# A two-layer decoder trunk in fp32: the order of work at the sublayer boundaries, the engine of the level differences, and where squares are added

## The chip, the cores and the metric

The kernel runs on one core of one Trainium2 chip. The metric is the device time of one execution in microseconds, from the first to the last instruction on that core and what lies around them. Five engines work side by side, each through its own list of instructions, and wait for each other with semaphores: TensorE (PE, matrix products), VectorE (DVE), ScalarE (ACT), GpSimd (POOL) and SyncE (SP), which issues nearly all of the transfers.

## The reference

A sequence of 512 tokens of width 1024 goes through two layers. Each layer has three sublayers: a SwiGLU feed-forward, a token mixer of three branches, and a second feed-forward. Every sublayer is wrapped in the same way, with shift, scale and gate computed from a conditioning vector c:

```
h = rms_norm(x, g_pre) * (1 + scale) + shift
x = x + res_w * gate * rms_norm(fn(h), g_post)
```

fn is `(silu(a) * b) @ w_out` with a, b the halves of `h @ w_in` and an inner width of 2816, or the mixer: one product with w_in, a gated linear recurrence with 6 heads (HGRN2), stick-breaking attention with 6 heads and dilated window attention with 12, each multiplied by its branch matrix and a sigmoid gate, summed and multiplied by w_out. All is fp32.

## The kernel before, in words

**Layout.** Activations lie turned: 128 features on the partitions, 8 such tiles (k or j) by 512 tokens. Most phases treat the tokens in two halves of 256. X is the residual stream, U and HH + HL the normed input.

**Products.** Every large product is made of three: a weight group in RAW (128 by 2048) is split into a rounded high half (ACT, `high(g)`, line 1164) and the low rest (DVE, `low(g)`, line 1562), and PE forms high x high, high x low and low x high (`three`, lines 769 to 771). RAW has two buffers, WH and WL have two, and for four groups around each boundary a second pair, WXH and WXL, stands in memory that the feed-forward's GL holds for its tiles 0 to 15. `beside(g)` (line 440) says which groups use it: before, the first two of the next stage. `free(g)` (line 444) says which earlier group must be used up before `high(g)`. SP's `load(g)` waits for the low half of group g - 2.

**Stages.** A layer is: first feed-forward in (22 groups, two tiles an iteration i, u = 0 or 1), its output product (11 groups, `rows_product`), boundary, mixer items (each one weight group, with the branches' work spread over eight slots k an item), merge of the branches (4 groups), output product (4 groups), boundary, second feed-forward, boundary. Everything is written out in order for each engine; nothing is planned at run time.

**The boundary** (lines 1218 to 1257 on ACT, 1530 to 1550 on DVE). `rows_product` ends with its last two groups column by column. ACT squares the outputs y, DVE adds the squares of two tiles (`pair_add`), PE sums over the partitions with a matrix of ones (`pair_sums`, line 779), ACT forms the root (`root_y`), DVE adds the gated, normed y to X (`residual`, lines 1494 and 1498). ACT squares the new X (`square_x`), PE sums these squares (`x_sum`, line 786, two tiles an instruction pair), `root_x`, and then for each tile DVE scales (U), ACT rounds (HH, `input_high`), DVE subtracts (HL). `first_pair` then multiplies the first two groups of the next stage, half by half.

**The modulation's columns** are computed beside the feed-forward in: SP loads four pieces of 256 KB per (i, u) right after the next weights, `ada_pieces` (lines 1602 to 1614) multiplies and adds them on DVE into one of two AACC buffers, `ada(i)` (line 827) on PE sums over the partitions with eight-record bursts of one-column products (line 832), and `ada_columns` copies four columns from PSUM to MOD. There are n = 11 such chunks in each layer's first feed-forward, 7 in the second of layer 0 and 2 in that of layer 1.

**A head of the recurrence** has seven levels. Each takes a difference of logarithms (POOL, `a_diff`, line 1968), two exponentials (ACT), two products KL and QL (DVE, lines 1737 and 1739), four small matmuls (PE, line 973) and a masked copy back (DVE, line 1721).

Of the kernel before, what the change touches and what calls it, by code (L numbers as in the profile page):

```python
# [11 lines left out]
ALU = mybir.AluOpType  # L12
# [3 lines left out]
P = 128  # L16
D = 1024
SEQ = 512
# [198 lines left out]
def body(nc, ctx, t, out):  # L217
# [165 lines left out]
    z_done, x_done, x_sq = (sig(n) for n in ("z_done", "x_done", "x_sq"))  # L383
# [56 lines left out]
    def beside(g):  # L440

        return g % NG in (G_MIX, G_MIX + 1, G_FFN2, G_FFN2 + 1) or (g % NG < 2 and now[0] + g // NG > 0)

    def free(g):

        if beside(g):
            back = max((e for e in ROW_ENDS if e <= g), default=0) - 3
        else:
            back = g - (4 if beside(g - 2) else 2)
        if back >= 0:  # L450
            return used(back)
        now[0] -= 1
        last = used(back + NG)
        now[0] += 1
        return last
# [197 lines left out]
    with nc.Block() as block:  # L653
# [112 lines left out]
            def _(pe):  # L766
# [28 lines left out]
                def first_pair(p, g0, done):  # L795
# [4 lines left out]
                    for half in range(2):  # L800
# [4 lines left out]
                        for n, (k, u, i) in enumerate(order):  # L805
# [6 lines left out]
                            if not half and p and (u, i) == (1, 1) and k >= KT // 2:  # L812
                                x_sum(p, 1, k - KT // 2)

                def ffn_in(p, f, g0):
# [11 lines left out]
                    def ada(i):  # L827

                        pe.wait_ge(ada_part, at(ada_part, i * KT + (ADA_BEFORE[f] + 2) * KT))
                        pe.wait_ge(ada_out, at(ada_out, ADA_BEFORE[f] + i))  # L830
                        for q in range(4):
                            mm = pe.matmul(PS[:, 4, q:q + 1], AACC[i % 2][:, q * P:(q + 1) * P], ones[:, 0:1],  # L832
# [4 lines left out]
                    for i in range(1, FI // 2):  # L837
                        for u in range(2):
# [8 lines left out]
                def rows_product(g0, n, rh, rl, ready, b, bank_free=None):  # L847


                    def column(i, j, half):  # L850
                        wh = WH[(g0 + i) % 2][:, :].rearrange("p (k c) -> p k c", k=2)
                        wl = WL[(g0 + i) % 2][:, :].rearrange("p (k c) -> p k c", k=2)
# [43 lines left out]
                def ffn_out(f, g0, b):  # L896
# [4 lines left out]
                    def bank_free(half, j):  # L901
                        if half and j == 0:
# [226 lines left out]

                def merged(i):  # L1130
                    if i == 0:
                        pe.wait_ge(br_mul, at(br_mul, KT))
# [6 lines left out]
                for l in range(DEPTH):  # L1139
# [9 lines left out]
                    rows_product(G_WO, 4, lambda k: HH[:, k, :], lambda k: HL[:, k, :], merged, 3 * l + 1)  # L1149
# [7 lines left out]
            def _(act):  # L1157
# [68 lines left out]
                def boundary(b, g):  # L1226
# [11 lines left out]
                    for q in range(4):  # L1238
# [224 lines left out]
            def _(dve):  # L1463
# [35 lines left out]

                def input_scaled(p, half, j):  # L1500
# [27 lines left out]
                def boundary(b, g):  # L1528
# [19 lines left out]
                    inputs(b + 1, 0, lambda q: residual(b, 1, q))  # L1548
# [483 lines left out]
```

## Time and profile before

| | us |
|---|---|
| median of 3 runs | 3120.86 (3119.76 to 3122.25) |
| the profiled execution | 3121.1 |
| its span | 3119.3 |
| PE busy | 2929.9 |
| DVE busy | 1541.3 |
| ACT busy | 1005.0 |
| POOL busy | 193.1 |

The mean granted TensorE clock is 0.975 of full speed. The page names each group of instructions by line, engine, result and operands. The idle time before a group is put down to what released it, and only PE's idle time is near the sum of what the span holds beyond its work.

### The profile page before, as it was taken

How to read it: one execution, taken by the hardware profiler on the slowest of the kernel's cores; microseconds unless marked ns; L12 is line 12 of the kernel's file. 1: busy time of each engine (PE TensorE's matmuls, PEld its weight loads, DVE VectorE, ACT ScalarE, POOL GpSimd, SP SyncE). 2: the span in 40 equal slices, each digit the busy share in tenths (PEclk: the TensorE clock that was granted, in tenths of full speed). 3: DMA queues.
4: the chain of work that ended last, by engine and by line, in shares of the span. 5: the costliest groups of instructions: out<-in, count | busy, mean ns of one | idle time of the engine just before them, and what ended most of it. 6: DMA issues, size and time to landing. Idle time of an engine off the chain costs nothing.

```text
span 3119.3 us, 40607 instructions
## 1 busy us (share of the span) xinstructions
PE 2929.9 (94%) x16999; PEld 2558.1 (82%) x16999; DVE 1541.3 (49%) x2236; ACT 1005.0 (32%) x1455; POOL 193.1 (6%) x188
## 2 busy tenths in 40 slices
PE   6999898989999988999989989899899999899998
PEld 5888897777788788889988879877777887888897
DVE  5555236777344446542255552477753554453323
ACT  3322124444422323222242221354443232332212
POOL 1000001221100020000000000021211002000000
PEclk7999999999999999999999999999999999999999
DMA  6555331222112233542226542222111232343321
GB/s 238 176 189 189 109 96 61 61 62 68 41 55 82 81 127 104 189 135 95 97 88 195 186 167 89 88 62 75 51 52 41 68 95 81 109 122 95 102 89 55
DMA packets 358854, 324.53 MB, mean 104 GB/s; under 512 B 12300, under 2 KB 305552, under 8 KB 357776
## 3 DMA queue, kind: packets, MB, share of 16 engines
q1 hardware_dynamic: 357136, 319.77, 32.4%
q8 instruction: 135, 2.21, 0.3%
q10 hardware_dynamic: 1536, 2.16, 0.2%
q14 instruction: 47, 0.39, 0.0%
HBM read 313.43 MB, written 6.29 MB: 102 GB/s over the span
## 4 chain that ended last, share of the span: by engine, by line
PE 85%; DVE 7%; ACT 3%; issue 2%; POOL 0%; ACTq 0%; DVEq 0%; POOLq 0%
PE PS L769 25%; PE PS L771 24%; PE PS L770 24%; PE PS L973 2%; PE PS L786 2%; DVE WL L1573 1%; PE PS L1048 1%; PE PS L1010 1%; PE PS L1070 1%; PE PS L1034 1%; PE PS L1025 1%; PE PS L1022 1%; PE PS L832 1%; ACT WH L1164 1%; PE PS L779 1%
## 5 line engine op out<-in xcount | busy, mean ns | idle before, releaser
L769 PE MATMUL PS<-HH,WH 128*128 128x512 f32 (+1 forms) x2512 | 974.3, 388 | 27.3 <-DVE WL L1562 10.3
L771 PE MATMUL PS<-HH,WL 128*128 128x512 f32 (+1 forms) x2512 | 948.7, 378 | 0.0
L770 PE MATMUL PS<-HL,WH 128*128 128x512 f32 (+1 forms) x2512 | 946.9, 377 | 0.0
L1562 DVE TENSOR_TENSOR WL<-RAW,WH 128x2048 fp32r<-128x2048 f32 x142 | 325.5, 2292 | 515.5 <-ACT WH L1164 515.5
L769 PEld LDWEIGHTS PS<-HH,WH 128*128 128x128 f32 x2512 | 475.7, 189 | 116.7 <-DVE WL L1573 13.7
L771 PEld LDWEIGHTS PS<-HH,WL 128*128 128x128 f32 x2512 | 475.0, 189 | 88.7
L770 PEld LDWEIGHTS PS<-HL,WH 128*128 128x128 f32 x2512 | 476.1, 190 | 82.0 <-issue 2.9
L1164 ACT ACTIVATE WH<-RAW 128x2048 fp32r<-128x2048 f32 x142 | 271.8, 1914 | 792.6 <-PE PS L771 792.6
L769 PE MATMUL PS<-GH,WH 128*128 128x256 f32 x1408 | 405.0, 288 | 18.2 <-DVE WL L1562 17.5
L771 PE MATMUL PS<-GH,WL 128*128 128x256 f32 x1408 | 403.7, 287 | 0.0
L770 PE MATMUL PS<-GL,WH 128*128 128x256 f32 x1408 | 403.3, 286 | 0.0
L769 PEld LDWEIGHTS PS<-GH,WH 128*128 128x128 f32 x1408 | 272.1, 193 | 19.6 <-DVE WL L1562 18.4
L771 PEld LDWEIGHTS PS<-GH,WL 128*128 128x128 f32 x1408 | 271.3, 193 | 0.0
L770 PEld LDWEIGHTS PS<-GL,WH 128*128 128x128 f32 x1408 | 270.9, 192 | 0.4
L1573 DVE TENSOR_TENSOR WL<-RAW,WH 128x512 fp32r<-128x512 f32 (+1 forms) x264 | 173.4, 685 | 145.0 <-ACT WH L1173 144.5
L1597 DVE TENSOR_TENSOR SB<-SB,PS 128x512 f32<-128x512 f32 x88 | 60.5, 687 | 336.2 <-PE PS L771 336.2
L1613 DVE SCALAR_TENSOR_TENSOR AACC<-AW,CC,AACC 128x512 f32<-128x512 f32 x217 | 162.9, 751 | 20.8 <-DVE AACC L1613 0.9
L1173 ACT ACTIVATE WH<-RAW 128x512 fp32r<-128x512 f32 (+1 forms) x264 | 145.9, 601 | 82.9 <-PE PS L771 53.1
L1272 ACT ACTIVATE SB<-PS 128x512 f32<-128x512 f32 x88 | 52.7, 599 | 266.0 <-PE PS L771 261.0
L769 PE MATMUL PS<-HH,WXH 128*128 128x256 f32 x320 | 98.5, 308 | 23.4 <-DVE HL L1512 23.4
L1968 POOL TENSOR_TENSOR AD<-AB 128x512 f32<-128x512 f32 x84 | 97.1, 1173 | 184.0 <-ACT AE L1326 103.9
L973 PEld LDWEIGHTS PS<-QL,KL 128*64 128x64 f32 (+6 forms) x672 | 76.0, 177 | 38.2 <-DVE QL L1739 29.1
(225 smaller groups left out, 3470.3 us busy)
## 6 DMA issues: line engine op xcount, KB each, us to landing
RAW<-in_ffn_w_in SPq DMA_DIRECT2D x176, 512.0 KB, 5.2
RAW<-in_w_in SPq DMA_DIRECT2D x132, 512.0 KB, 4.7
AW<-in_w_ada SPq DMA_DIRECT2D x248, 256.0 KB, 4.8
RAW<-in_ffn_w_out SPq DMA_DIRECT2D x88, 512.0 KB, 4.2
AWB<-in_w_ada SPq DMA_DIRECT2D x5, 2048.0 KB, 16.0
RAW<-in_w_out SPq DMA_DIRECT2D x16, 512.0 KB, 4.0
x_kept<-X SPq DMA_DIRECT2D x2, 2048.0 KB, 7.4
X<-x_kept SPq DMA_DIRECT2D x2, 2048.0 KB, 10.1
```

What stands on the lines that cost most here:

```text
L769: pe.matmul(o, ah, bh, start=start, stop=skip, skip_group_check=skip)
L770: pe.matmul(o, ah, bl, start=False, stop=skip, skip_group_check=skip)
L771: return pe.matmul(o, al, bh, start=False, stop=stop or skip, skip_group_check=skip)
L786: mm = pe.matmul(y_at(half, 0), ones, XSQ[q][:, e, :], start=(q == 0 and e == 0), stop=True, skip_group_check=True)
L973: mm = pe.matmul(PS[0:keys, 2 + n % 2, c * 64:(c + 1) * 64], KL[n % 2][:, c * P:c * P + keys], QL[n % 2][:, c, :], start=True, stop=True)
L1164: act.activation(halves_of(g)[0][:, 0:n], RAW[g % 2][:, 0:n], ACT.Copy).then_inc(w_high, 1)
L1173: act.activation(WH[slot][:, q * n:(q + 1) * n], RAW[slot][:, q * n:(q + 1) * n], ACT.Copy).then_inc(w_high if q == 3 else part_high, 1)
L1562: dve.tensor_tensor(wl[:, 0:n], RAW[g % 2][:, 0:n], wh[:, 0:n].bitcast(F32), ALU.subtract).then_inc(w_low, 1)
L1573: ins = dve.tensor_tensor(WL[slot][:, part], RAW[slot][:, part], WH[slot][:, part].bitcast(F32), ALU.subtract)
L1597: dve.tensor_tensor(SB[u][:, :], SB[u][:, :], PS[:, 2 * u + 1, :], ALU.mult).then_inc(gated, 1)
L1613: ins = dve.scalar_tensor_tensor(acc, w, CC[:, k:k + 1], acc, ALU.mult, ALU.add)
L1968: pool.tensor_tensor(level_view(AD[n % 2][:, :], k), b, b[:, :, w // 2 - 1:w // 2].broadcast_to([P, SEQ // w, w]), ALU.subtract).then_inc( ...
```

## The change

- Squares of x: DVE's new `square_pair` adds the second tile's squares onto the first, and `x_sum` multiplies one tile and not two. At the kernel's start, eight `square_pair` stand ahead of the first inputs. For the second half, `x_sum` moves from k = 4 to 7 of the first pair to k = 3, 4 and 5 (two there).
- ACT's boundary squares x of the first half after q = 0 and 1 (before: 1 and 2), and `root_y` of the second half moves behind the second `input_high`. DVE's boundary places `pair_add` and `square_pair` between the residuals.
- `beside(g)` now holds for the last two groups before a boundary; both wait for the use of the group four before the boundary. The first two groups behind it use WH and WL, and the third (e + 2) waits for the use of group e.
- `rows_product` begins its first group with the columns (1, 4..7), then (0, 0..3), (0, 4..7), (1, 0..3), and asks for the banks one quarter at a time. The mixer's output product gets such a function too, `merged_free`.
- Feed-forward in: DVE runs `ada_pieces(i, u)` ahead of `ffn_tile(i, u)`. PE runs ada(0) behind group (1, 0) and ada(i) behind group (i, 1), before: ada(i - 1) there and the last at the end. The sums alternate between banks 4 and 5. SP's order stays.
- `a_diff` moves from POOL to DVE, one level ahead of its use.
- `low(G_BR)` moves from behind the last tile of the last item to slot 3 of that item.

```diff
     def beside(g):
-        return g % NG in (G_MIX, G_MIX + 1, G_FFN2, G_FFN2 + 1) or (g % NG < 2 and now[0] + g // NG > 0)
+        return g % NG in HALVED
     def free(g):
         if beside(g):
-            back = max((e for e in ROW_ENDS if e <= g), default=0) - 3
+            back = min(e for e in ROW_ENDS if e > g) - 4
         else:
             back = g - (4 if beside(g - 2) else 2)
...
                 def x_sum(p, half, q):
-                    pe.wait_ge(x_sq, at(x_sq, 8 * p + 4 * half + q + 1))
-                    for e in range(2):
-                        mm = pe.matmul(y_at(half, 0), ones, XSQ[q][:, e, :],
-                                       start=(q == 0 and e == 0), stop=True, skip_group_check=True)
+                    pe.wait_ge(x_pair, at(x_pair, 8 * p + 4 * half + q + 1))
+                    mm = pe.matmul(y_at(half, 0), ones, XSQ[q][:, 0, :], start=(q == 0), stop=True, skip_group_check=True)
...
-                            if not half and p and (u, i) == (1, 1) and k >= KT // 2:
-                                x_sum(p, 1, k - KT // 2)
+                            if not half and p and (u, i) == (1, 1) and 3 <= k <= 5:
+                                x_sum(p, 1, k - 3)
+                                if k == 5:
+                                    x_sum(p, 1, 3)
...
                             group(u)
-                            if u and i <= n:
-                                ada(i - 1)
-                    if n == FI // 2:
-                        ada(FI // 2 - 1)
+                            if (i, u) == (1, 0):
+                                ada(0)
+                            if u and i < n:
+                                ada(i)
...
-                        for half in (1, 0) if i == 0 else (0, 1):
-                            for j in range(KT):
-                                if i == 0 and bank_free:
+                        for half, j0 in ((1, 4), (0, 0), (0, 4), (1, 0)) if i == 0 else ((0, 0), (0, 4), (1, 0), (1, 4)):
+                            for j in range(j0, j0 + 4):
+                                if i == 0 and j == j0:
                                     bank_free(half, j)
...
+                def merged_free(half, j):
+                    pe.wait_ge(br_mul, at(br_mul, {(1, 4): KT - 2, (0, 0): KT - 1}.get((half, j), KT)))
...
                         square_y(b, 1, q)
-                        if q in (1, 2) and not last:
-                            square_x(b + 1, 0, 2 * q - 2)
-                            square_x(b + 1, 0, 2 * q - 1)
-                    root_y(b, 1)
+                        if q < 2 and not last:
+                            square_x(b + 1, 0, 2 * q)
+                            square_x(b + 1, 0, 2 * q + 1)
                     if last:
+                        root_y(b, 1)
                         return
                     for j in range(KT):
                         input_high(b + 1, 0, j)
+                        if j == 1:
+                            root_y(b, 1)
...
+                def square_pair(p, half, q):
+                    dve.wait_ge(x_sq, at(x_sq, 8 * p + 4 * half + q + 1))
+                    dve.tensor_tensor(XSQ[q][:, 0, :], XSQ[q][:, 0, :], XSQ[q][:, 1, :], ALU.add).then_inc(x_pair, 1)
...
                     for q in range(4):
                         residual(b, 0, q)
-                        if q:
-                            pair_add(b, 1, q - 1)
+                        if q and not last:
+                            square_pair(b + 1, 0, q - 1)
+                        if q in (1, 3):
+                            pair_add(b, 1, q // 2)
+                    if not last:
+                        square_pair(b + 1, 0, 3)
+                    pair_add(b, 1, 2)
                     pair_add(b, 1, 3)
...
-                    inputs(b + 1, 0, lambda q: residual(b, 1, q))
+                    def second(q):
+                        residual(b, 1, q)
+                        if q:
+                            square_pair(b + 1, 1, q - 1)
+                    inputs(b + 1, 0, second)
+                    square_pair(b + 1, 1, 3)
...
                         for u in range(2):
-                            ffn_tile(f, g0, i, u)
-                            if u == 0 and 1 < i <= n + 1:
-                                ada_columns(f, i - 2)
                             if i < n:
                                 ada_pieces(f, i, u)
-                    for i in range(min(n, FI // 2 - 2), n):
-                        ada_columns(f, i)
+                            ffn_tile(f, g0, i, u)
+                            if u == 0 and 1 <= i <= n:
+                                ada_columns(f, i - 1)
+                    if n == FI // 2:
+                        ada_columns(f, n - 1)
...
                 def a_head(h, k):
+                    if k == 0:
+                        a_diff(h, 0)
+                    if k + 1 < A_LEVELS:
+                        a_diff(h, k + 1)
...
+                            if (m, k) == (NM - 1, 3):
+                                low(G_BR)
                             mixers(m, k)
                     take(NM - 1, 1)
-                    low(G_BR)
```

## Rows read from the trace of the kernel before

**Rows 1.** Page, part 1: busy us (share of the span) and instructions of each engine.
```profile
PE 2929.9 (94%) x16999; PEld 2558.1 (82%) x16999; DVE 1541.3 (49%) x2236; ACT 1005.0 (32%) x1455; POOL 193.1 (6%) x188
```
**Rows 2.** Waits: engine, line, waited for: us in total, times, longest.
```profile
PE PS L769 <- DVE WL L1562: 34.2, 9, 4.4
...
PE PS L832 <- DVE MOD L1620: 15.2, 2, 7.6
```
**Rows 3.** Timeline at b = 0, ACT, DVE, PE: start, us, instruction [idle before].
```profile
426.64 1.92 ACT L1164 ACTIVATE WH<-RAW 128x2048 fp32r<-128x2048 f32 x1 [9.47 <-PE PS L771]
438.04 1.91 ACT L1164 ACTIVATE WH<-RAW 128x2048 fp32r<-128x2048 f32 x1 [9.47 <-PE PS L771]
...
439.98 2.29 DVE L1562 TENSOR_TENSOR WL<-RAW,WH 128x2048 fp32r<-128x2048 f32 x1 [9.09 <-ACT WH L1164]
...
442.32 0.58 PE L769 MATMUL PS<-GH,WH 128*128 128x256 f32 x1 [4.39 <-DVE WL L1562]
```
**Rows 4.** Stretch: us, busy PE, PEld, DVE, ACT, POOL, clock, DMA share, GB/s.
```profile
400.00:430.00 30.00, 30.00 (x255) 30.00 (x254) 5.99 (x3) 5.75 (x3) 0.00 (x0) 1.00 0.21 79
```
**Rows 5.** Timeline of boundary b = 0: DVE, ACT and PE.
```profile
461.85 0.88 DVE L1494 SCALAR_TENSOR_TENSOR Z<-PS,POST,NR 128x256 f32<-128x256 f32 x2 [3.27 <-ACT NR L1181]
...
474.42 0.47 ACT L1179 ACTIVATE NLN<-PS,EPSC 128x256 f32<-128x256 f32 x1 [1.57 <-PE PS L786]
...
480.75 0.36 PE L769 MATMUL PS<-HH,WXH 128*128 128x256 f32 x1 [2.02 <-DVE HL L1512]
...
500.17 0.38 PE L769 MATMUL PS<-HH,WXH 128*128 128x256 f32 x1 [2.60 <-DVE HL L1512]
```
**Rows 6.** Timeline behind boundary b = 0, DVE.
```profile
506.86 2.29 DVE L1562 TENSOR_TENSOR WL<-RAW,WH 128x2048 fp32r<-128x2048 f32 x1 [1.32 <-ACT WH L1164]
```
**Rows 7.** Feed-forward in: timeline (PE, DVE, SP), DMA from 224.7 to 236.7, stretch.
```profile
208.41 0.95 PE L832 MATMUL PS<-CT,AACC 128*128 128x1 f32 x8
...
213.43 3.31 DVE L1613 SCALAR_TENSOR_TENSOR AACC<-AW,CC,AACC 128x512 f32<-128x512 f32 x4
...
222.44 2.29 DVE L1562 TENSOR_TENSOR WL<-RAW,WH 128x2048 fp32r<-128x2048 f32 x1 [1.25 <-ACT WH L1164]
...
224.76 1.00 SPq L688 DMA_DIRECT2D RAW<-in_ffn_w_in x2
...
GB/s 0 0 0 38 125 164 237 294 326 348 336 352 336 304 290 312 299 364 369 416 396 416 410 403 307 130 21 0 0 0 0 0 0 0 0 0 0 0 0 10
...
200.90:223.61 22.71, 22.71 (x105) 18.92 (x104) 12.80 (x16) 6.07 (x6) 0.00 (x0) 1.00 0.59 185
```
**Rows 8.** Timeline, PE: merge and output product; chain: sums at the start.
```profile
1072.97 0.77 PE L769 MATMUL PS<-YH,WH 128*128 128x512 f32 x1 [3.19 <-DVE WL L1562]
...
1124.82 0.35 PE L769 MATMUL PS<-HH,WH 128*128 128x256 f32 x1 [3.33 <-issue]
...
59.21 6.69 PE PS L786 x16
```
**Rows 9.** Heads: two timeline rows of DVE, then groups (busy, mean ns | idle).
```profile
579.43 0.41 DVE L1739 TENSOR_TENSOR QL<-AQ,AE 128x256 f32<-128x256 f32 x1
...
699.73 1.33 DVE L1739 TENSOR_TENSOR QL<-AQ,AE 128x256 f32<-128x256 f32 x1
...
L1968 POOL TENSOR_TENSOR AD<-AB 128x512 f32<-128x512 f32 x84 | 97.1, 1173 | 184.0 <-ACT AE L1326 103.9 <-DVE AB L1714 79.5 <-issue 0.2
...
L1747 DVE TENSOR_TENSOR KD<-AB 128x512 f32<-128x512 f32 x12 | 8.2, 684 | 0.0
```
**Rows 10.** Stretches behind waits of PE; the seventh figure is the granted clock.
```profile
442.30:449.10 6.80, 6.78 (x37) 6.78 (x38) 2.30 (x1) 2.19 (x4) 0.00 (x0) 0.62 0.87 248
...
523.20:530.00 6.80, 6.77 (x29) 6.49 (x30) 3.94 (x8) 2.00 (x5) 3.10 (x3) 0.54 0.49 154
691.40:698.20 6.80, 6.75 (x39) 5.48 (x39) 5.55 (x9) 1.75 (x5) 3.29 (x3) 1.00 0.50 154
1072.90:1079.70 6.80, 6.73 (x17) 5.37 (x18) 2.29 (x1) 0.08 (x1) 0.00 (x0) 0.55 0.85 281
```

More of the change, by code:

```diff
@@ L382, in body @@
     n1_mm, n1_ln, n1_r = (sig(n) for n in ("n1_mm", "n1_ln", "n1_r"))
-    z_done, x_done, x_sq = (sig(n) for n in ("z_done", "x_done", "x_sq"))
+    z_done, x_done, x_sq, x_pair = (sig(n) for n in ("z_done", "x_done", "x_sq", "x_pair"))
     n2_mm, n2_ln, n2_r = (sig(n) for n in ("n2_mm", "n2_ln", "n2_r"))
@@ L829, in ada @@
                         pe.wait_ge(ada_part, at(ada_part, i * KT + (ADA_BEFORE[f] + 2) * KT))
-                        pe.wait_ge(ada_out, at(ada_out, ADA_BEFORE[f] + i))
+                        pe.wait_ge(ada_out, at(ada_out, max(ADA_BEFORE[f] + i - 1, 0)))
                         for q in range(4):
-                            mm = pe.matmul(PS[:, 4, q:q + 1], AACC[i % 2][:, q * P:(q + 1) * P], ones[:, 0:1],
+                            mm = pe.matmul(PS[:, 4 + i % 2, q:q + 1], AACC[i % 2][:, q * P:(q + 1) * P], ones[:, 0:1],
                                            start=True, stop=True)
@@ L841, in ffn_in, with rows_product @@
                             group(u)
-                            if u and i <= n:
-                                ada(i - 1)
-                    if n == FI // 2:
-                        ada(FI // 2 - 1)
-                def rows_product(g0, n, rh, rl, ready, b, bank_free=None):
+                            if (i, u) == (1, 0):
+                                ada(0)
+                            if u and i < n:
+                                ada(i)
+                def rows_product(g0, n, rh, rl, ready, b, bank_free):
                     def column(i, j, half):
-                        wh = WH[(g0 + i) % 2][:, :].rearrange("p (k c) -> p k c", k=2)
-                        wl = WL[(g0 + i) % 2][:, :].rearrange("p (k c) -> p k c", k=2)
+                        wh, wl = (w[:, :].rearrange("p (k c) -> p k c", k=2) for w in halves_of(g0 + i))
                         cols = HALVES[half]
@@ L901, in bank_free @@
                     def bank_free(half, j):
+                        if (half, j) == (1, 4):
+                            pe.wait_ge(x_done, at(x_done, 8 * b))
                         if half and j == 0:
@@ L1148, in _ @@
                     merge()
-                    rows_product(G_WO, 4, lambda k: HH[:, k, :], lambda k: HL[:, k, :], merged, 3 * l + 1)
+                    rows_product(G_WO, 4, lambda k: HH[:, k, :], lambda k: HL[:, k, :], merged, 3 * l + 1, merged_free)
                     ffn_in(3 * l + 2, 1, G_FFN2)
@@ L1619, in ada_columns @@
                     ch = i + ADA_FIRST if f == 0 else i + ADA_ALL - ADA_OWN if i < ADA_OWN else i - ADA_OWN
-                    dve.tensor_copy(MOD[:, 4 * ch:4 * ch + 4], PS[:, 4, 0:4]).then_inc(ada_out, 1)
+                    dve.tensor_copy(MOD[:, 4 * ch:4 * ch + 4], PS[:, 4 + i % 2, 0:4]).then_inc(ada_out, 1)
                 def take(m, i):
@@ L1714, in a_prepare, with a_diff @@
                         dve.tensor_tensor_scan(AB[h % 2][:, :], const("reset"), AB[h % 2][:, :], 0.0, ALU.mult, ALU.add).then_inc(p_log, 1)
+                def a_diff(h, k):
+                    n = A_LEVELS * h + k
+                    dve.wait_ge(p_log, at(p_log, 3 * h + 3))
+                    dve.wait_ge(v_decay, at(v_decay, max(n - 1, 0)))
+                    w = P >> k
+                    b = level_view(AB[h % 2][:, :], k)
+                    dve.tensor_tensor(level_view(AD[n % 2][:, :], k), b,
+                                       b[:, :, w // 2 - 1:w // 2].broadcast_to([P, SEQ // w, w]), ALU.subtract).then_inc(v_diff, 1)
                 def level_out(h, k):
@@ L1909, in _ @@
                 for half in range(2):
+                    for q in range(4):
+                        square_pair(0, half, q)
+                for half in range(2):
                     inputs(0, half)
@@ L1960, in _ @@
             def _(pool):
-                def a_diff(h, k):
-                    n = A_LEVELS * h + k
-                    pool.wait_ge(p_log, at(p_log, 3 * h + 3))
-                    pool.wait_ge(v_decay, at(v_decay, max(n - 1, 0)))
-                    w = P >> k
-                    b = level_view(AB[h % 2][:, :], k)
-                    pool.tensor_tensor(level_view(AD[n % 2][:, :], k), b,
-                                       b[:, :, w // 2 - 1:w // 2].broadcast_to([P, SEQ // w, w]), ALU.subtract).then_inc(v_diff, 1)
                 def a_head(h, k):
@@ L1976, in a_head @@
                         pool.tensor_tensor(QB[h % 2][:, :], AQ[h % 2][:, :], AK[h % 2][:, :], ALU.mult).then_inc(i_qk, 1)
-                    if k < A_LEVELS:
-                        a_diff(h, k)
                 def mixers(m, k):
```

2 lines of the change are left out of this document (removed).

## The prediction, made before the result was known

> **What bounds the kernel now.** I read the page first: TensorE (PE) is busy for 94% of the span, VectorE (DVE) for half of it [rows 1]. So a change pays only where PE stands still, runs at half clock or issues matmuls that go away, and it costs wherever PE is made to wait. I then read the waits: PE waited 34.2 us in 9 waits for the low half of a weight group and 15.2 us in 2 waits for a column of the modulation [rows 2]. Last I went through the timelines of one boundary, of one steady iteration of the first feed-forward product, of the merge and of one head, and took prices from them. There are 6 boundaries (b = 0 to 5), 5 of which lead into another stage: b = 0 and 3 into the mixers, b = 1, 2 and 4 into a feed-forward.
>
> **The last two weight groups (gain 40.7).** Before every boundary the last group is split only when its buffer is free: ACT at 438.04 after the group at 426.64, DVE from 439.98, PE resumes at 442.32 after 4.39 us [rows 3]. The granted clock of what follows is 0.62 [rows 10], that is mostly the 1.2 GHz level: the 120 matmuls from 442.32 to the square sums at 459.1 take 16.8 us, and at 0.118 us each (30.0 us by 255, [rows 4]) they would take 14.2. The change gives both last groups buffers of their own, free one group (11.4 us) earlier, so the last low half is ready 4 us before it is wanted. The wait recurs six times; the slow stretch behind it costs 1.8 to 2.9, mean 2.4. 6 x (4.4 + 2.4) = 40.7.
>
> **The boundary itself (gain 6.0 each, 30 for five).** I count from D, the first residual (461.85, [rows 5]); DVE's step for one residual is 1.52 us (two Z and one X), a pair sum 0.35 to 0.42. After the change: x_pair 0 at D+3.5, 1 at D+5.75, 2 at D+7.6, 3 at D+8.35, since four square_pair and the residuals now stand in one row on DVE. PE has half as many fp32 sums, each waits for DVE, and the last is out at D+8.95, before at D+12.5 (ACT's logarithm at 474.42, [rows 5]). The y sums of the second half start at D+11.3 (before D+14.9). root_y now stands behind the first two input_high, so the first input product starts at D+12.8 and not at D+18.9 (480.75). Then something new is late: residual(b, 1, 0) is in DVE's queue ahead of the second low half and must wait for that root, so PE waits 2.4 us for k = 1; each pair of inputs then costs DVE 3.1 + 0.4 us against 2.84 on PE, and the x sums, moved up to k = 3 to 5, hold PE some 2.8 us at k = 5. The second half starts at D+31.2 (before D+38.3, 500.17). That is 7.1; 1.1 I give back for a slow stretch more. Bounds 4 and 8.
>
> **Group e+2 (loss 21).** What pays for the buffers is the group after the first pair: its buffer is no longer a different one, so its high half waits for the last use of group e. That use comes at D+40.2; ACT 1.9, DVE 2.3 (the row at 506.86 shows such a step done before PE wants it, [rows 6]), ready at D+44.5, while PE is free at D+42.7. Into the mixers DVE still has to take one tile behind it (0.7): 2.5 each, twice. Into a feed-forward it now has four pieces of the modulation ahead of the first product gated (2.95 + 0.7): 5.3 each, three times. 5 + 16 = 21.
>
> **Merge and heads (gain 23.4).** The low half of the first branch group moves ahead of the last tile, leaving 0.8 of 3.19 us, and the slow stretch behind (0.55 over 6.8 us would cost 3.0) should go: 5.4 a layer. merged_free lets the output product begin in two banks that the merge does not use: 3.33 a layer [rows 8]. Twice, 17.4. Level differences: 84 of 1.17 us leave GpSimd (POOL), 84 of 0.68 (as KD) enter DVE, 4.3 us a head at 0.61 from start to start [rows 9]. While POOL works on one, DVE's QL takes 1.33 us and not 0.41 [rows 9]; by the head at 699, QL, QB and KD return 0.9 + 0.8 + 0.8. So DVE's load grows by under 2 us a head, and ACT gets its differences a step sooner. I walked two heads: PE's waits stay at 1.8 in one and fall from 2.7 to 0.5 in the other. Value 6 for all twelve; bounds +15 and -30 (a loss, every added DVE microsecond seen).
>
> **End of the first feed-forward (gain 22), start (gain 2.7).** The last column's 7.6 us wait goes [rows 2], with 0.35, 1.0 of slow small matmuls and 2.8 and 1.5 of slow stretches: 22 in two layers. At the start the eight sums of a half take 6.69 us at half clock [rows 8]; four fewer save 3.3, of which DVE's eight square_pair leave 2.7.
>
> **The modulation's pieces (loss 91).** This decides the sign. In the steady loop DVE ends the low half at 224.7 (222.44 + 2.29); only then does SP issue the next weights (224.76), and behind them in the same queue the four pieces of AW. DMA traffic runs until about 232.5 and the last piece lands near 233.0, 8.3 after the low half [rows 7]. Before, DVE wants these pieces one group later, so nobody waits. The change puts ada_pieces(i, u) in front of ffn_tile(i, u) but leaves SP alone: DVE wants them at once. It finishes the fourth at 8.3 + 0.8 = 9.1 after the low half. ada(i) now stands on PE right behind group (i, 1), which ends 11.0 after group (i, 0); the low half ends 4.3 after that group's end. Wait per iteration: 4.3 + 9.1 + 0.05 - 11.0 = 2.45 us. The order closes a loop: two groups and one ada took 22.7 us, and take 25.2. For i = 2 and up that is 9 + 9 iterations in the two first feed-forwards, 5 in layer 0's second (n = 7), none in layer 1's (n = 2): 23 x 2.45 = 56. At the start of a feed-forward DVE is further behind: its chain per group is 8.3 + 0.8 + 0.65 + 2.3 = 12.05 against PE's 11.0, and ada(1) ends it. Counted from the low half of group e+2, DVE has the next ones at 12.1 and 24.2 and the pieces (1, 1) at 24.2 + 9.1 = 33.3. At the kernel's start PE runs (1, 0) at once, waits 0.3 for the next low half and is at ada(1) at 23.2: 10.4 in all. In the three others it starts 3.65 later (the pieces (0, 0) and a product, above) and is there at 26.5: 6.8 each. Layer 1's first pays 4 more, since its pieces may be issued only after DVE's copy of the lower bounds. 35 in all. Bounds of the 2.45: 1.9 and 3.0.
>
> **The clock behind the new waits (loss 40).** Waits of this size leave the clock at 1.00 in some cases (691.4, after 3.31 us) and bring it to about 0.54 in others (523.2, after 2.78) [rows 10]. Of 13 waits of 2.6 to 3.3 us in this trace, 6 were followed by a slow stretch, which cost about 2.2. Each new wait has 0.9 us of one-column matmuls behind it. 23 x 0.46 x 2.2 = 23, and 17 for the seven long ones (2.4 each). Bounds 5 and 75.
>
> The section "HAM oscillation — how this bites in real kernels" of TensorE: Matmul & The Clock Gate (the Trainium skill) says that an array which waits for its data each time round starts every next piece at the low clock. The trace shows that only about half of such waits do; by the page all 23 would, which is the third rival.
>
> **Sum.** -40.7 - 30 + 21 - 17.4 - 6 - 22 - 2.7 + 56 + 35 + 40 = +33. The profiled execution took 3121.1 us (span 3119.3), the median of the runs is 3120.9; 3154.
>
> **Rivals.**
> 1. The pieces do not hold anything (the transfers land sooner than the queue's order lets me think, or PE's ada has slack I miss): all gains stay, 97.8 net of nothing lost but group e+2's clock (about 10): 3033. Against it: the SP rows follow the low half within 0.1 us and the traffic takes 8 us; nothing of SP is changed. It turns the sign if the wait per iteration is under 1 us. Chance 0.15.
> 2. The waits come, but the clock hardly falls: 3121 - 7 + 5 = 3119. The case at 691.4 speaks for it. Chance 0.13.
> 3. It falls behind each wait, for 3.4 us a time or more: 40 becomes 75, 3189. The waits for the weights speak for it (all six), but they are 4.4 long. Chance 0.15.
> 4. DVE does not keep up in the heads: the differences stand in front of KL and QL, 3 us more per head, on top of the forecast: 3154 + 36 + 6 = 3196. For it: the added instructions stand ahead of those that PE waits for. Against: what POOL's absence returns. Chance 0.07.
>
> **Chances.** Forecast 0.50, its own range 3125 to 3180. Everything within 0.2% (6 us, about what a measurement can tell from no change) comes from rival 2 and the forecast's lower edge: 0.11. Faster: rival 1 and a third of rival 2, 0.20. Slower: 0.69. The range runs from 3100 to 3200; rival 1 lies outside.
>
> **What would show it.** PE's waits for DVE's last AACC piece before the one-column matmuls, some 2.4 us, about 27 of them, would show the main step right; a steady iteration of 22.7 us would show it wrong. The six waits of 4.39 should be gone, the first input product should start 12 to 14 us after the first residual, and a new wait of 2.5 and 5.3 us for a low half should stand behind the first pair. The merge's 3.19 should be under 1 and its 3.33 gone. PEclk should show more tenths under 9 within the first feed-forwards. If the kernel is faster, the step on the pieces has failed.

## The result, and the profile after

The changed kernel took 3203.9 us (median of 4 runs, 3198.3 to 3206.2), the kernel before 3120.3 (4 runs on the same chip, 3119.2 to 3122.3). The ratio is 1.0265, 95% interval 1.0247 to 1.0282: 83.5 us slower, where 33 were forecast. The sign and the place were right; the time lies 4 us above the range.

The page of the changed kernel, span and part 1:

```profile
span 3201.2 us, 40463 instructions
...
PE 2965.2 (93%) x16903; PEld 2567.1 (80%) x16903; DVE 1560.0 (49%) x2368; ACT 1010.0 (32%) x1455; POOL 96.0 (3%) x104
```

PE has 96 matmuls fewer than in [rows 1] (48 sums of squares, each recorded as two), and yet is busy 35.3 us longer, and idle 236.0 us instead of 189.4. Fewer matmuls in more busy time means slower ones: the mean granted clock is 0.960, before 0.975. The idle time is waits. The waits of PE in the changed kernel (line, waited for: us, times, longest):

```profile
PE PS L832 <- DVE AACC L1633: 100.6, 25, 10.7
PE PS L769 <- DVE SB L1617: 19.4, 3, 9.1
PE PS L974 <- DVE AS L1751: 11.7, 12, 1.2
...
PE PS L769 <- DVE BQ L1670: 4.4, 2, 2.2
```

The first line is the forecast's main step: before, those one-column matmuls waited twice for a column [rows 2], now 25 times for the last piece. The second and the last are group e+2, late at all five entries (forecast 5.3 three times with 4 more in one, 2.5 twice). The third was 18.8 us before the change. The 34.2 us for the low half of a weight group [rows 2] are gone but for 2.3.

By the marks of the timelines, the four stretches that hold a feed-forward in (from the kernel's start, or from the y sums of the boundary before it, to its output product) grew by 47.8, 40.5, 53.2 and 10.6 us, 152 together. Every other stretch became shorter, 70 together: the feed-forwards' output products, to the y sums, 6.0 to 9.3 each, merge and output product of the mixer 13.3 and 13.1, boundary, heads and branches 5.9 and 7.8.

A steady iteration of the changed kernel, DVE and SP (start, us, instruction [idle before]):

```profile
231.15 2.29 DVE L1582 TENSOR_TENSOR WL<-RAW,WH 128x2048 fp32r<-128x2048 f32 x1 [1.25 <-ACT WH L1166]
...
233.47 1.00 SPq L688 DMA_DIRECT2D RAW<-in_ffn_w_in  x2
...
234.52 2.52 SPq L680 DMA_DIRECT2D AW<-in_w_ada  x4
239.88 3.31 DVE L1633 SCALAR_TENSOR_TENSOR AACC<-AW,CC,AACC 128x512 f32<-128x512 f32 x4 [5.77 <-DMA AW<-in_w_ada]
243.12 0.68 DVE L1617 TENSOR_TENSOR SB<-SB,PS 128x512 f32<-128x512 f32 x1
```

and PE in the same stretch:

```profile
243.25 1.05 PE L832 MATMUL PS<-CT,AACC 128*128 128x1 f32 x8 [3.27 <-DVE AACC L1633]
```

Read from the end of the low half, 231.15 + 2.29 = 233.44. SP issues the next weights 0.03 us later and the pieces behind them. DVE stands idle for 5.77 us, takes four pieces one after another and is done at 243.19, 9.75 us after the low half. PE ended its group at 239.99 and waits.

The granted clock (seventh figure) right behind four of these waits and, in the last row, during the first of the four:

```profile
216.40:219.80 3.40, 3.40 (x11) 2.62 (x12) 2.38 (x2) 0.24 (x1) 0.00 (x0) 0.59 0.07 16
244.20:247.60 3.40, 3.40 (x10) 2.62 (x11) 2.40 (x2) 0.26 (x1) 0.00 (x0) 0.52 0.05 15
272.10:275.50 3.40, 3.40 (x10) 2.73 (x11) 2.20 (x2) 0.06 (x1) 0.00 (x0) 0.57 0.08 23
300.40:303.80 3.40, 3.40 (x9) 2.67 (x9) 1.67 (x2) 0.00 (x0) 0.00 (x0) 0.50 0.25 73
211.80:215.20 3.40, 0.40 (x2) 0.00 (x0) 2.83 (x4) 1.91 (x1) 0.00 (x0) 1.00 0.44 171
```

Mostly the 1.2 GHz level, four times of four: in 3.4 us PE gets 9 to 11 matmuls of 512 columns done where the full clock has room for 15 or more (at 0.23 us each in the timeline). Steady waits are those of the sums from ada(2) on; there are 21, and all are followed by such a stretch. For the first feed-forward as a whole:

```profile
122.00:380.52 258.52, 226.24 (x944) 184.87 (x945) 118.64 (x140) 54.44 (x55) 0.00 (x0) 0.91 0.48 153
```

The same stage took 210.68 us at 0.98 before.

The first boundary. DVE's first residual, ACT's logarithm of the x sum, and the low half of group e+2:

```profile
500.41 0.88 DVE L1498 SCALAR_TENSOR_TENSOR Z<-PS,POST,NR 128x256 f32<-128x256 f32 x2 [3.28 <-ACT NR L1183]
...
509.47 0.47 ACT L1181 ACTIVATE NLN<-PS,EPSC 128x256 f32<-128x256 f32 x1 [0.61 <-PE PS L785]
...
542.57 2.29 DVE L1582 TENSOR_TENSOR WL<-RAW,WH 128x2048 fp32r<-128x2048 f32 x1 [5.60 <-ACT WH L1166]
```

PE there and, in the last row, at the merge of layer 0:

```profile
511.79 2.00 PE L779 MATMUL PS<-YSQ,CT 128*128 128x256 f32 x8 [0.93 <-DVE YSQ L1486]
513.43 0.47 PE L769 MATMUL PS<-HH,WH 128*128 128x256 f32 x1
...
517.23 0.46 PE L769 MATMUL PS<-HH,WH 128*128 128x256 f32 x1 [2.01 <-DVE HL L1521]
...
545.61 0.35 PE L769 MATMUL PS<-WH,HH 128*128 128x256 f32 x1 [2.21 <-DVE BQ L1670]
...
1105.65 0.47 PE L769 MATMUL PS<-YH,WH 128*128 128x512 f32 x1 [0.83 <-issue]
```

Counted from D = 500.41: the logarithm at D+9.1 [rows 5: D+12.6], the y sums at D+11.4, the first input product at D+13.0 [rows 5: D+18.9], then 2.01 for the second. The merge's first wait fell from 3.19 to 0.83 and the 3.33 behind it is gone [rows 8].

### The profile page after: what moved, and what is told of

It reads as the page before. It is cut to its first block and busy times, and to the rows that moved or that the text cites. A ratio compares the mean times of both kernels' runs of the same rounds, so it can differ in the third digit from the quotient of the medians.

```text
span 3201.2 us, 40463 instructions
## 1 busy us (share of the span) xinstructions
PE 2965.2 (93%) x16903; PEld 2567.1 (80%) x16903; DVE 1560.0 (49%) x2368; ACT 1010.0 (32%) x1455; POOL 96.0 (3%) x104
## 5 line engine op out<-in xcount | busy, mean ns | idle before, releaser
L769 PE MATMUL PS<-HH,WH 128*128 128x512 f32 (+1 forms) x2704 | 1057.2, 391 | 42.9 <-DVE SB L1617 19.4
L770 PE MATMUL PS<-HL,WH 128*128 128x512 f32 (+1 forms) x2704 | 1023.3, 378 | 0.0
L771 PE MATMUL PS<-HH,WL 128*128 128x512 f32 (+1 forms) x2704 | 1023.1, 378 | 0.0
L769 PEld LDWEIGHTS PS<-HH,WH 128*128 128x128 f32 x2704 | 527.6, 195 | 139.4 <-issue 26.5
L771 PE MATMUL PS<-GH,WL 128*128 128x256 f32 x1152 | 326.2, 283 | 0.0
L770 PE MATMUL PS<-GL,WH 128*128 128x256 f32 x1152 | 325.6, 283 | 0.0
L769 PE MATMUL PS<-GH,WH 128*128 128x256 f32 x1152 | 324.1, 281 | 0.0
L1593 DVE TENSOR_TENSOR WL<-RAW,WH 128x512 fp32r<-128x512 f32 (+1 forms) x264 | 167.5, 662 | 144.5 <-ACT WH L1175 144.0
L769 PEld LDWEIGHTS PS<-GH,WH 128*128 128x128 f32 x1152 | 217.9, 189 | 0.1
L771 PEld LDWEIGHTS PS<-GH,WL 128*128 128x128 f32 x1152 | 217.3, 189 | 0.0
L770 PEld LDWEIGHTS PS<-GL,WH 128*128 128x128 f32 x1152 | 216.7, 188 | 0.1
L1175 ACT ACTIVATE WH<-RAW 128x512 fp32r<-128x512 f32 (+1 forms) x264 | 145.7, 600 | 63.9 <-PE PS L771 35.3
```

The source lines that it names most:

```text
L769: pe.matmul(o, ah, bh, start=start, stop=skip, skip_group_check=skip)
L770: pe.matmul(o, ah, bl, start=False, stop=skip, skip_group_check=skip)
L771: return pe.matmul(o, al, bh, start=False, stop=stop or skip, skip_group_check=skip)
L1175: act.activation(WH[slot][:, q * n:(q + 1) * n], RAW[slot][:, q * n:(q + 1) * n], ACT.Copy).then_inc(w_high if q == 3 else part_high, 1)
L1593: ins = dve.tensor_tensor(WL[slot][:, part], RAW[slot][:, part], WH[slot][:, part].bitcast(F32), ALU.subtract)
```

## The experiments

The ratios are to the kernel before on the same chip (3118.8 to 3120.9 us).

**Without the feed-forward part.** DVE takes the tile ahead of the pieces, PE sums one iteration later in one bank, as before; all else as changed.

```diff
-if i < n: ada_pieces(f, i, u)
 ffn_tile(f, g0, i, u)
-if u == 0 and 1 <= i <= n: ada_columns(f, i - 1)
+if u == 0 and 1 < i <= n + 1: ada_columns(f, i - 2)
+if i < n: ada_pieces(f, i, u)
...
-if (i, u) == (1, 0): ada(0)
-if u and i < n: ada(i)
+if u and i <= n: ada(i - 1)
```

> The changed kernel with its feed-forward-in as before: ffn_tile ahead of ada_pieces on DVE, ada(i - 1) behind group (i, 1) on PE, one bank for the sums. Everything else of the change stays. Theory (DVE asks for the four AW pieces right behind the low half that also releases the transfers ahead of them): the 152 us that the four feed-forward-in stretches grew by go away, the 70 us gained elsewhere stay; with the wait for group e + 2 that is about 3035 us (3025 to 3050). Rival (the waits come from the boundary, the buffers or the heads, and the feed-forward only shows them): it stays above 3120.

Measured: 3039.5 us (3032.1 to 3048.3), ratio 0.974 [0.972, 0.976]. So the feed-forward part costs 3203.9 - 3039.5 = 164 us, and everything else gains 81. That is within the 3025 to 3050 expected. The runs of this version lie 16 us apart, so both figures are good to a few us only. Its waits, where 7.6 us twice are back and the entries are short:

```profile
PE PS L832 <- DVE MOD L1640: 15.2, 2, 7.6
...
PE PS L769 <- DVE SB L1617: 6.8, 3, 2.4
```

**The pieces ahead of the weights in SP's queue.** The changed kernel; only the order of the DMAs differs.

```diff
-if 2 * i + u + 1 < FI: group_after(2 * i + u + 1)
+if (i, u) == (0, 0): group_after(1)
 if i < chunks(l, f): pieces(i, u, ...)
+if 0 < 2 * i + u and 2 * i + u + 1 < FI: group_after(2 * i + u + 1)
```

> The changed kernel with one thing moved: SP issues the pieces of AW for (i, u) ahead of the next weight group and not behind it (for (0, 0) as before). Theory: the waits of PE at the one-column matmuls (21 of about 3.3 us and four of 6 to 11) go, with them the slow clock behind them, and the gain at the end of the first feed-forwards stays: 3015 to 3040, some 15 below the kernel whose feed-forward-in is undone. Rival 1 (DVE's added instructions before ffn_tile are what costs, whatever the transfers do): 3150 or more. Rival 2 (the weights, now second in the queue, come late instead): 3060 to 3120, with waits of ACT for RAW.

Measured: 3028.3 us (3026.1 to 3033.7), ratio 0.971 [0.969, 0.972]. That is within the 3015 to 3040 expected, and both rivals have fallen: the same transfers in another order are worth 176 us. SP's load of the next weights waits for a low half, and whatever stands behind it in SP's list waits too. A place ahead of it means here that the pieces are issued a whole group earlier, 11.4 us before DVE takes them, and DVE finds all four there:

```profile
213.31 2.84 SPq L680 DMA_DIRECT2D AW<-in_w_ada  x4
...
224.66 3.31 DVE L1635 SCALAR_TENSOR_TENSOR AACC<-AW,CC,AACC 128x512 f32<-128x512 f32 x4
```

No wait at the one-column matmuls is left, and the first feed-forward (here from 122.00 to its output product) runs without a gap:

```profile
122.00:322.11 200.11, 200.11 (x920) 166.71 (x918) 112.18 (x133) 52.75 (x53) 0.00 (x0) 1.00 0.57 184
```

**DVE's order alone.** The pieces ahead of the tile, PE's sums as before.

```diff
 if i < n: ada_pieces(f, i, u)
 ffn_tile(f, g0, i, u)
-if u == 0 and 1 <= i <= n: ada_columns(f, i - 1)
+if u == 0 and 1 < i <= n + 1: ada_columns(f, i - 2)
...
-if (i, u) == (1, 0): ada(0)
-if u and i < n: ada(i)
+if u and i <= n: ada(i - 1)
```

> The changed kernel with PE's order of the column sums as before (ada(i - 1), one bank), and DVE's pieces still ahead of ffn_tile. It tells PE's place of the sum apart from DVE's order. Theory: PE no longer waits for the pieces at its sums, but DVE's chain per group (landing 6.4, four pieces 3.3, product 0.6, low half 2.3 = 12.6 against PE's 10.95 + 0.4) now sets the pace through w_low: two groups take 25.3 instead of 22.7, 21 times, and the clock falls less, since each wait is shorter: 3035 + 55 + 15 = 3105 (3090 to 3130). Rival (only PE's early sum costs, DVE has slack): about 3035, as the kernel with the whole stage undone.

Measured: 3115.6 us (3109.1 to 3123.8, 10 runs), ratio 0.998 [0.997, 1.000]: 76 us above the first experiment. PE doesn't want the pieces at once here, yet it waits 24 times, for the copy that stands behind pieces and tile in DVE's queue:

```profile
PE PS L832 <- DVE MOD L1640: 45.7, 24, 5.7
```

Most of the steady waits are 1 to 2.2 us. The pace is the expected one: from ada(0) to the last but one sum of the first feed-forward, 118.97 to 348.56, an iteration takes 25.5 us (25.3 expected, 22.7 before), although most of the waiting is for the copy and not for a low half. So of the 164 us 76 come with DVE's order even when PE sums late, and 88 with PE's summing one iteration earlier.

In this run a recurring wait doesn't always bring the clock down. The first of these stretches stands behind a wait of 2.00 us, the second behind one of 2.45:

```profile
197.50:200.90 3.40, 3.40 (x10) 2.68 (x10) 0.00 (x0) 1.33 (x1) 0.00 (x0) 0.58 1.15 316
1261.10:1264.50 3.40, 3.40 (x16) 2.81 (x16) 0.00 (x0) 1.33 (x1) 0.00 (x0) 1.00 1.11 318
```

Of its 14 waits of 1.5 to 2.6 us at the sums (without those that another wait follows at once), 10 have a slow stretch behind them and 4 have none.

**Filler ahead of the sums.** The changed kernel with twelve 512-column matmuls into an unused bank ahead of each ada(i) from i = 1 on, so that PE works where it would wait.

```diff
 if u and i < n:
+    for r in range(12):
+        pe.matmul(PS[:, 6, :], HH[:, r % KT, 0:P], HH[:, 0, :], start=True, stop=True)
     ada(i)
```

> The changed kernel with 12 more matmuls of 512 columns (2.7 us at 2.4 GHz) on PE ahead of each ada(i), i from 1, into bank 6, which nothing uses in that stage; they add work and change no result. They lie inside the waits of 3.2 us. Theory (half of the step's cost is the slow clock behind the waits, not the waits): the slow stretches behind 21 waits go, 1.7 to 3.4 us of lost time each 3.4 to 6.8 us long: 3204 - 40 = 3164 (3150 to 3175), the waits' ends where they were. Rival 1 (the clock is set by something else): 3204 or more. Rival 2 (the loop has no room for more PE work): 3204 + 25.

Measured: 3159.4 us (3150.7 to 3173.4), ratio 1.012 [1.009, 1.014]. 324 matmuls more, and 44 us less than the changed kernel; 40 were expected. The wait at the sums, and the clock behind two of them:

```profile
PE PS L832 <- DVE AACC L1635: 35.1, 24, 8.4
```

```profile
214.60:218.00 3.40, 3.40 (x16) 2.79 (x16) 2.23 (x2) 0.10 (x1) 0.00 (x0) 1.00 0.14 29
241.00:244.40 3.40, 3.40 (x16) 2.79 (x17) 2.28 (x2) 0.14 (x1) 0.00 (x0) 1.00 0.11 25
```

The filler mostly ends before the pieces do (0.4 to 1.4 us of most steady waits are left), so it takes little time of its own, and the gain comes from the clock. The profiled execution shows it, though it is the slowest of the four and only 30 us faster than that of the changed kernel: the other 16903 matmuls are busy 42 us less, the filler adds 73 of busy time and takes 60 of idle time away. It is not all of the clock's part: behind the long waits (the first is 8.4 us) and behind 3 of the 21 steady ones, one of them only 0.9 us long, the clock still falls.

**The tile first, once.** With SP's order mended, DVE forms the tile (0, 0) of each feed-forward ahead of the four pieces (0, 0).

```diff
-if i < n: ada_pieces(f, i, u)
+if i < n and (i, u) != (0, 0): ada_pieces(f, i, u)
 ffn_tile(f, g0, i, u)
+if (i, u) == (0, 0): ada_pieces(f, 0, 0)
```

> e2_sp_early (3028.3 us), and VectorE forms the first tile of a feed-forward ahead of the first four pieces of the modulation. Theory (pieces and group e+2 add up in DVE's queue): in e2 PE still waits 5.16, 9.11 and 5.17 us for the second weight group's low half at the three entries; with the tile first, each becomes about 2.5 as at the entries into the mixers. 12 us of waits and some 3 of slow clock go: 3013, range 3008 to 3020. Rival (the wait is the buffer's alone, the pieces do not matter): the waits stay, 3028.

Measured: 3015.0 us (3012.8 to 3018.0), ratio 0.966 [0.965, 0.967]. The three waits:

```profile
PE PS L976 <- DVE AS L1755: 11.8, 12, 1.2
PE PS L787 <- DVE XSQ L1509: 11.7, 12, 3.4
...
PE PS L771 <- DVE SB L1621: 6.8, 3, 2.4
```

19.4 became 6.8, and 3013 was expected: the entry's wait was buffer and pieces together, as the step on group e+2 has it. The next four start from this kernel.

**The buffers back.**

```diff
-return g % NG in HALVED
+return g % NG in (G_MIX, G_MIX + 1, G_FFN2, G_FFN2 + 1) or (g % NG < 2 and now[0] + g // NG > 0)
...
-back = min(e for e in ROW_ENDS if e > g) - 4
+back = max((e for e in ROW_ENDS if e <= g), default=0) - 3
```

> e5_entry, but the buffers of the weight groups are dealt out as in the kernel before (the last two groups of a row product share, the group after the first pair has its own). Theory (the forecast's terms): six waits of 4.4 us with a slow stretch of 2.4 behind each come back (+41), five waits of about 2.5 go (-13): 28 us above e5, about 3041, range 3033 to 3050. Rival (the waits for the buffer merely move, the same transfers being late either way): within 6 us of e5.

Measured: 3038.2 us (3034.5 to 3047.3), ratio 0.974 [0.972, 0.976], 23 above. The old wait is back (six of 4.4 us) and the new one gone:

```profile
PE PS L771 <- DVE WL L1584: 27.8, 7, 4.4
```

The deal is a gain of 23 net; 28 were forecast. In the profiled executions (18 us apart) it is all idle time, 144.0 us against 122.8, and PE's busy time is no longer. The clock falls behind all six old waits, but it also fell behind all five of 2.2 to 2.4 us for group e+2 that they replace, and for those the expectation had nothing.

**The first pair's order.** In the second half of the pair behind a boundary all products of group e come ahead of all of e+1.

```diff
-order = [(k, u, i) for k in range(KT // 2 if half else KT) for u in range(2) for i in range(2)]
-if half:
-    order += [(k, u, i) for u in range(2) for i in range(2) for k in range(KT // 2, KT)]
+order = ([(k, u, i) for u in range(2) for k in range(KT) for i in range(2)] if half else
+         [(k, u, i) for k in range(KT) for u in range(2) for i in range(2)])
```

> e5_entry, but in the second half of the first pair behind a boundary all products of the first group come ahead of all of the second, so the first group's buffer is free some 5 us earlier. Theory (group e+2's low half is late because PE holds the buffer to the end of the pair): the five waits of about 2.5 us go and what slow clock stands behind them, 8 to 12 us below e5: about 3003, range 2998 to 3008. Rival (ACT and DVE are busy with the boundary's own work then and cannot split the group earlier): same as e5 within 3 us; if TensorE now wants the second half's inputs faster than DVE makes them, up to 5 slower.

Measured: 2996.6 us (2992.7 to 3004.6), ratio 0.960 [0.959, 0.962]: 18 below, more than the 8 to 12 expected; the profiled one is its slowest execution, 12 below. This is the fastest version, 124 us under the kernel before. The three waits for SB are gone and those for BQ are 0.5 us:

```profile
PE PS L787 <- DVE XSQ L1508: 9.9, 12, 3.4
...
PE PS L771 <- DVE BQ L1673: 1.0, 2, 0.5
```

PE's idle time is 109.5 us against 122.8. What is beyond the waits goes together with the clock: it was 0.985 in the profiled execution and 0.988 to 0.991 in the three others (2992.7 to 2997.9 us), against 0.985 to 0.987 in the four of the version it starts from. Why it is higher in those three is not shown.

**Level differences back on GpSimd.** a_diff as it stood, in POOL's queue.

```diff
-dve.tensor_tensor(level_view(AD[n % 2][:, :], k), b, ..., ALU.subtract).then_inc(v_diff, 1)
+pool.tensor_tensor(level_view(AD[n % 2][:, :], k), b, ..., ALU.subtract).then_inc(v_diff, 1)
```

> e5_entry, but the 84 level differences are back on GpSimd. Theory (the forecast's value): 6 us above e5. Rival A (the added DVE time costs more than POOL's absence gives back): up to 30 us below e5. Rival B (contention of the two engines was the larger thing): 10 to 20 us above. The waits of PE for ACT's level output in the heads tell where.

Measured: 3022.2 us (3018.9 to 3024.7), ratio 0.968 [0.967, 0.970]: 7 above, 6 expected. The groups show why it is a gain although DVE has more to do:

```profile
L1996 POOL TENSOR_TENSOR AD<-AB 128x512 f32<-128x512 f32 x84 | 97.8, 1181 | 182.9 <-ACT AE L1332 102.8 <-DVE AB L1738 79.5 <-issue 0.2
...
L1763 DVE TENSOR_TENSOR QL<-AQ,AE 128x256 f32<-128x256 f32 x84 | 52.9, 630 | 0.0
L1780 DVE TENSOR_TENSOR QB<-AQ,EB 128x512 f32<-128x512 f32 x12 | 14.1, 1172 | 0.0
```

and the same groups with the differences on DVE:

```profile
L1747 DVE TENSOR_TENSOR AD<-AB 128x512 f32<-128x512 f32 x84 | 56.2, 681 | 0.0
L1777 DVE TENSOR_TENSOR QL<-AQ,AE 128x256 f32<-128x256 f32 x84 | 34.8, 415 | 0.0
...
L1794 DVE TENSOR_TENSOR QB<-AQ,EB 128x512 f32<-128x512 f32 x12 | 8.2, 684 | 0.0
```

DVE pays 56.2 us for the differences and gets 18.1 + 5.9 back here; KL (44.0 to 35.0), one of the two KD (14.1 to 8.2) and the short low halves WL (171.8 to 167.7) become shorter too. By the two pages DVE's busy time rises by 5.3 us in all, 1559.5 to 1564.8. PE's waits for AS go from 19.8 to 11.8.

**The square sums over eight tiles again.** DVE adds no pairs.

```diff
-mm = pe.matmul(y_at(half, 0), ones, XSQ[q][:, 0, :], start=(q == 0), stop=True, skip_group_check=True)
+for e in range(2):
+    mm = pe.matmul(y_at(half, 0), ones, XSQ[q][:, e, :],
+                   start=(q == 0 and e == 0), stop=True, skip_group_check=True)
```

> e5_entry (3015.0 us), but TensorE sums the residual's squares over eight tiles again and DVE adds no pairs (everything else as in e5). Theory: 44 more fp32 sums on PE; at the start eight at the low clock (0.84 us each, 6.7 together, of which DVE's pair sums return 4), at the five boundaries 40 at about 0.42, 17 us, of which those in the first half (20) partly lie where PE waits for the chain of DVE and ACT anyway, and DVE's eight pair sums a boundary (0.4 each) return something there. Together 8 to 18 us above e5, about 3028. Rival (PE is never the late one at the boundary, DVE is): the same as e5 or up to 6 below it.

Measured: 3019.4 us (3017.3 to 3025.8), ratio 0.968 [0.967, 0.970]: 4 above, not 8 to 18. PE is busy 9.6 us longer (2902.0 against 2892.4) and idle 7.1 less: in place of the 11.7 us for XSQ stand 4.0, waiting for ACT's squares. (The sums are 48, 8 + 40, and not the 44 that the expectation begins with.) The pairs take a matmul away and put a wait for DVE in its place; all of them together are worth 4 us, which is hardly more than the runs differ among themselves.

**The feed-forward part alone**, on the kernel before.

```diff
+if i < n: ada_pieces(f, i, u)
 ffn_tile(f, g0, i, u)
-if u == 0 and 1 < i <= n + 1: ada_columns(f, i - 2)
-if i < n: ada_pieces(f, i, u)
+if u == 0 and 1 <= i <= n: ada_columns(f, i - 1)
...
-if u and i <= n: ada(i - 1)
+if (i, u) == (1, 0): ada(0)
+if u and i < n: ada(i)
```

> The kernel before (3120.9 us) with only the feed-forward part of the change: DVE takes the pieces ahead of the tile, TensorE's one-column sums one iteration earlier, in two banks. Theory: this part alone costs what the changed kernel lost by it, 3203.9 - 3039.5 = 164 us, less the longer entry waits (19 us, with 7 of slow clock) that need the new buffers too: 3121 + 138 = 3259, range 3245 to 3272. Rival (the parts add up exactly, the entries included): 3285. Second rival (most of the loss comes from the buffers and the pieces together): under 3230.

Measured: 3290.7 us (3288.6 to 3294.9), ratio 1.055 [1.053, 1.057]: 172 above before. The theory that some 26 us of it need the new buffers has fallen, and the first rival (3285) is right; the parts add up to within 8 us. The waits at the entries are short, as the theory says, but others stand in their place:

```profile
PE PS L832 <- DVE AACC L1613: 104.9, 25, 11.9
...
PE PS L769 <- DVE MOD L1620: 8.7, 2, 4.4
...
PE PS L769 <- DVE SB L1597: 7.3, 3, 5.3
```

Waits for SB are 12 us shorter than in the changed kernel, but those for pieces are 4.3 longer (the four first ones 11.91, 8.68, 5.51 and 8.20, against 10.72, 7.26, 6.83 and 6.31). And the output product waits 8.7 for the copy of the last column: in the old order of columns it begins with bank 4, in which this column's sum stands, and in the new one with banks 6 and 7.

Not undone one by one were the order of work at the boundary, the columns' order of the output products with `merged_free`, and the place of `low(G_BR)`. For these there are only the traces and the sum.

## Why the prediction was wrong in its size

The direction came from one step, the pieces that DVE wants one group earlier while SP sends them as before, and that step held: it is undone by SP's order alone. What failed is its price, in two terms: the wait per iteration (2.45 us forecast, 3.3 measured) and, above all, the clock behind the waits (40 us, or 34 net of what the last columns give back; 71 net measured).

**The wait per iteration.** "It finishes the fourth at 8.3 + 0.8 = 9.1 after the low half", and so 2.45 us. I took the landing of the last piece as what counts and let DVE work off the others meanwhile. The landing was right (by the trace 4.8 to 5.3 us from issue, so the last is there 8.4 us after the low half), but DVE doesn't begin until 6.44 us after the low half, when the first is there, and then needs 3.31 us for the four in a row, although that duration stood in [rows 7]: 9.75. Group (i, 1) ended 6.55 after the low half, not 6.7. 9.75 - 6.55 = 3.20. There are 21 steady waits (8 + 8 + 5), not 23, since the last sum of each first feed-forward doesn't wait, with 69.5 us, mean 3.3, against 56.

**The clock.** This is the larger error. "23 x 0.46 x 2.2 = 23, and 17": the share came from 13 single waits in different places. Behind the 21 waits of the loop the clock fell every time. Against the kernel without the feed-forward part, PE's idle time is up by 99.8 us (236.0 against 136.2; the forecast's terms for it are 56 + 35 + 8.5 - 15.9 = 84, where 8.5 is the pieces' share of group e+2 and 15.9 the two columns' waits), and its busy time by 71.1 for the same matmuls, 2965.2 against 2894.1 (forecast 40 - 6 = 34); the mean clock, 0.960 against 0.983, says the same. So of the error in this part (by the medians 164 - 117.5 = 47, by the profiles 53) some 16 us are waits and 37 clock. Rival 3 had this right (75 for the clock, 3189 in all); I gave it 0.15 because single waits of 3.3 us had left the clock at 1.00 [rows 10]. TensorE: Matmul & The Clock Gate (the Trainium skill), section "HAM oscillation — how this bites in real kernels", says of a loop that waits some 3 to 5 us for its data each time round that every next piece starts at the low clock. The rows of these 21 waits, 2.5 to 4.3 us long, agree. The prediction's "by the page all 23 would" went beyond the page, since its own waits were to be 2.45 us, and of the waits of 1.5 to 2.6 us in DVE's order alone only 10 of 14 brought the clock down.

**The long first waits.** Forecast 10.4 and 6.8 three times; measured 10.72, 7.26, 6.83 and 6.31. The 4 us more in layer 1's first feed-forward came, but at its entry: 9.07 there, and 5.17 at the two others (forecast 5.3). Entries into the mixers: 2.21 twice (forecast 2.5). Right; and the use of group e's buffer came at D+40.2, ACT's row at 540.62, to the tenth.

**The gains.** Forecast without the feed-forward part: -40.7 - 30 + 12.5 - 17.4 - 6 - 2.7 = -84.3; measured -81 by the medians and -89 by the profiled executions. The total is closer than its terms. Singly: the buffers 28 forecast and 23 measured, the level differences 6 and 7.1. At the boundary the logarithm came at D+9.1 (forecast 8.95), the y sums at D+11.4 (11.3), the first input product at D+13.0 (12.8), the second's wait was 2.01 (2.4). At the start the first weight product came 1.45 us earlier, not 2.7 (95.67 to 94.22). The end of the first feed-forward: the kernel with all parts mended is 24.5 us faster than the one with the old feed-forward part; 22 were forecast; by the profiled executions it is 15, 13.4 of them idle time. What I didn't see is that the pair sums bring only 4 of the 33 forecast for boundary and start. How much of the rest the boundary's new order brings was not measured by itself.

**The other rivals.** The pieces did hold (rival 1 has fallen: 3033 needed steady iterations of 22.7, they are 27.1 to 29.5 in the first feed-forward). The clock did fall (rival 2). DVE keeps up in the heads (rival 4): PE's waits for AS fell from 18.8 to 11.7 us.

Open: why the clock falls behind each wait of this loop and behind 6 of 13 others of 2.6 to 3.3 us. The one-column matmuls right behind the wait don't decide it. They also stand behind the waits of DVE's order alone, of which 4 of 14 left the clock at 1.00; and they are missing behind the six of 4.4 us before the boundaries and the five of 2.2 to 2.4 for group e+2 in the version with the tile first, all of which brought it down. No run has a recurring wait of 3 us and more in this loop without them.

## What to carry to other kernels

When a consumer is moved ahead, look for the queue that feeds it and move the producer too: here the same 256 KB pieces, issued ahead of the weights and so one group earlier, turn 83 us lost into 92 won. A short wait that recurs in TensorE's loop costs more than its length (here 99.8 us more idle time brought 71.1 us of slower matmuls), so the clock behind it belongs in the sum at each recurrence unless rows of that very loop show it at 1.00. Price a chain by its serial part: arrival of the first piece plus all the work behind it, and not arrival of the last plus one step.

## What the runs showed of the hardware that was not expected

Useless matmuls can pay: 324 of them in front of 27 sums made the kernel 44 us faster, and behind 18 of the 21 steady sums the granted clock was 1.00, where without them it fell behind all 21. And VectorE is slower while GpSimd works: with 84 operations of 1.18 us on GpSimd, VectorE's 128x256 products QL and KL take 0.63 and 0.52 us in the mean, and 0.42 both with GpSimd free of them; the 128x512 product QB 1.17 us and 0.68. VectorE does each of GpSimd's 84 in 0.68 us, and since its other work becomes shorter, its busy time rises by 5.3 us and not by 56.
